# First layer's solve: read masks, gate products and two weight splits moved to GpSimd, and the first token half's reads put ahead of the state product

## The chip, the cores and the metric

One core of a Trainium2 chip runs the whole kernel. The metric is the time on the device in microseconds. The kernel before took 1139.92 us, the median of 3 runs (1139.75 to 1141.16).

## The reference, cut to what matters

The program is a small language model of three blocks on 256 tokens of width 1024, all in float32. The change lies in the first one, an RWKV-7 time mixing layer: 16 heads of 64 channels, each with a state matrix that is updated token by token.

```python
def _rwkv7_step(S, inp):
    r, w, k, v, a, b = inp
    sa = jnp.einsum('bhvk,bhk->bhv', S, a)
    S = S * w[:, :, None, :] + sa[..., None] * b[:, :, None, :] + v[..., None] * k[:, :, None, :]
    y = jnp.einsum('bhvk,bhk->bhv', S, r)
    return S, y
...
    yn = ((y - mean) * lax.rsqrt(var + LNX_EPS)).reshape(B, T, D) * lnx_w + lnx_b
    bonus = (jnp.sum(rh * kh * r_k, axis=-1, keepdims=True) * vh).reshape(B, T, D)
    out = ((yn + bonus) * g).astype(x.dtype)
    return out @ w_o
```

After it come a convolutional feed-forward layer, a latent attention layer with its own feed-forward layer, and a block with grouped attention, a state space branch and a gated feed-forward layer.

## The kernel before, in words

Each engine has its own program, written out by hand in one order; semaphores tie them together. No scheduler moves anything. VectorE is called DVE below, ScalarE ACT, GpSimd POOL, TensorE PE and SyncE SP.

Large weight matrices come through a ring of four tiles of 128 x 2048. A product in near-float32 precision is made of three matmuls, for which each tile is split in two: ACT rounds it to a high part (`split_act`, line 387), and DVE or POOL takes the difference for the low part (`split_lo`, line 393). A tile cannot be used before both are there.

The first layer does not run 256 steps of the scan. It treats the tokens as two halves of 128 and solves triangular systems, head by head:

1. The pair products (line 1172) of keys and queries, for 16 banks of two heads. In each bank one half is masked strictly below the diagonal by DVE (line 1684) and the other half is copied out by ACT (line 1513). Four banks take turns, so PE can be at most four banks ahead of the two. The halves that ACT copies are the reads: how a token's output reads what earlier tokens wrote. They are masked with the diagonal included (`"upto"`), later and in one piece of 128 x 2048 for each half of the tokens: `added_masked` (line 1678) for the tiles W_RB, `read_masked` (line 1729) for the tiles W_RK. All four masks are on DVE.
2. The inverse of the 32 x 32 diagonal blocks, on DVE: 31 steps of two small instructions each (lines 1667 and 1669), each waiting for the one before. Below this is called the recursion. Two splits of the tiles of w_v stand between its steps (`if j == 8 or j == 16`). DVE reaches the masks of line 1684 only after the recursion. The result goes through memory and back (lines 1857 and 1853), into tiles that POOL zeroes first (line 1824).
3. A product with the off-diagonal part (line 1296), then four sweeps of PE (`sweep`, lines 280 and 1313), each followed on DVE by sums (`summed`, lines 1742 and 1745). Between them DVE makes the means of the first right hand side (lines 1724 to 1726), sums of v (lines 1734 and 1735), the bonus terms (`bonus_added`, line 1753) and the gate products (`gated_rest`, lines 1761 and 1762).
4. The state product (lines 1329 and 1330), its turned counterpart (line 1335), the product of both (line 1365), the outputs (`y_bank`, lines 280 and 1355), their norms on ACT, DVE and POOL (`squares`, `variance`, line 1834), gating (`gated_out`) and turning (`o_turn`, line 1343), and then the product with w_o.

The recursion in the code:

```python
            for j in range(BS - 1):
                m, w = j + 1, BS - 1 - j
                outer = solve_tmp[:, 0:m * w].rearrange("p (t s) -> p t s", s=m)
                link(dve, nc.vector.tensor_tensor(outer, spread(y_turned[:, j:j + 1, 0:m], [P, w, m]),
                                                  spread(nd[:, j, j + 1:BS].unsqueeze(2), [P, w, m]), ALU.mult))
                op = nc.vector.tensor_tensor(y_turned[:, j + 1:BS, 0:m], y_turned[:, j + 1:BS, 0:m], outer, ALU.add)
```

In it `nd`, `y_turned` and `outer` (`solve_tmp`, in the tile `stat`) all lie in on-chip memory (SBUF), none in an accumulator bank.

Of the kernel before, what the change touches and what calls it, by code (L numbers as in the profile page):

```python
# [33 lines left out]
P = 128  # L34
# [114 lines left out]
def build(nc, A, const_dram, out):  # L149

    with ExitStack() as ctx:
# [806 lines left out]
        def start_dve(dve):  # L958
# [30 lines left out]
            for g, row in enumerate((3, 4)):  # L989
# [50 lines left out]
         bonus_summed, bonus_copied, n_mm, n_masked, prod_mm, prod_evac, lk_masked, rk_masked) = (  # L1040
            sem(n) for n in ("kk_ready", "kk_summed", "kk_wide", "kk_turned", "cum_ready", "decay_exp", "removal_ready", "keys_ready",
                             "queries_ready", "bonus_ready", "bonus_summed", "bonus_copied", "n_mm", "n_masked",
                             "prod_mm", "prod_evac", "lk_masked", "rk_masked"))
# [24 lines left out]
        Y_BANK = ((5, 2), (6, 7))  # L1068
# [14 lines left out]
        def rwkv_pe(pe):  # L1083
# [255 lines left out]
            def o_turn(a, q):  # L1339

                pe.wait_ge(o_ready, 2 * a + q + 1)
                for c in range(4 * q, 4 * q + 4):
                    mm = nc.tensor.transpose(bank[2 * a + q][:, c % 4 * P:(c % 4 + 1) * P],
                                             toks(W_YC)[:, a, c * P:(c + 1) * P], ident)
                mm.then_inc(o_mm, 1)

            def y_bank(a, q):
                out_bank = bank[Y_BANK[a][q]]
                for h in range(8 * q, 8 * q + 8):
                    cells, hv = out_bank[:, h % 8 * N:(h % 8 + 1) * N], slice(h * N, (h + 1) * N)  # L1350
                    by_columns(cells, rb[a][:, h, :], (u0, u1)[a][:, hv], h == 8 * q, False)
                    mm = by_columns(cells, rk[a][:, h, :], v[:, a, hv], False, a == 0 and h == 8 * q + 7)
                if a == 1:
                    for c in range(4 * q, 4 * q + 4):
                        mm = nc.tensor.matmul(out_bank[:, c % 4 * P:(c % 4 + 1) * P], query[:, c, P:2 * P], s1[:, c, :],
                                              start=False, stop=(c == 4 * q + 3))
                mm.then_inc(ymm, 1)

            pe.wait_ge(rk_masked, 1)
            y_bank(0, 0)  # L1360

# [6 lines left out]
            y_bank(0, 1)  # L1368
            pe.wait_ge(rk_masked, NT)
            pe.wait_ge(u1_ready, 2)  # L1370
# [22 lines left out]
        def rwkv_act(act):  # L1393
# [1958 lines left out]
```

## Time and profile before

| | us |
|---|---|
| median of 3 runs | 1139.92 |
| the profiled execution's own time | 1142.42 |
| its span, first to last instruction | 1140.6 |
| PE busy | 1112.7 (98%) |
| DVE busy | 788.9 (69%) |
| ACT busy | 548.1 (48%) |
| POOL busy | 168.8 (15%) |

PE is busy 98% of the span, so a change that shortens the kernel has to take away idle time of PE or make its matmuls fewer or faster. The rows further down are read like this: times are microseconds from the first instruction, `L393` is line 393 of the kernel, a name such as `arena<-bank,cst` says what is written and from what (`bank` is an accumulator bank; `arena`, `ring`, `stat`, `cst` and `cols` lie in SBUF), `x4` counts instructions merged in one row, and square brackets give the idle time of the engine just before and what ended it.

### The profile page before, as it was taken

What the parts mean: (1) busy time and instruction counts of PE and PEld (TensorE: products, weight loads), DVE (VectorE), ACT (ScalarE), POOL (GpSimd) and SP (SyncE); (2) the same over time, 40 slices, a digit from 0 to 9 for tenths busy, and PEclk for the clock granted to TensorE, in tenths of its full rate; (3) what the DMA queues carried; (4) which work ended last, traced back from release to release, by engine and by line L of the source; (5) the groups of instructions that cost most, each with busy time, mean ns of one, the idle gap of its engine ahead of it and who ended that gap; (6) DMA issues with size and microseconds to landing.
All of it is one profiled execution on the core that took longest, in us unless ns stands there. A gap on an engine that the chain in (4) does not pass through costs nothing.

```text
span 1140.6 us, 20141 instructions
## 1 busy us (share of the span) xinstructions
PE 1112.7 (98%) x8081; PEld 1012.4 (89%) x8081; DVE 788.9 (69%) x1089; ACT 548.1 (48%) x775; POOL 168.8 (15%) x211
## 2 busy tenths in 40 slices
PE   7999988999999999999999999999999999999998
PEld 6997887899998789989999988998779879999986
DVE  6997899677775658857677556686778776344443
ACT  5765454444443557845343354635544445333332
POOL 0132102111111011001111101640000001111100
PEclk9999999999999999999999999999999999999999
DMA  7553352646666566345666664554350546666552
GB/s 224 181 162 111 92 170 60 162 120 182 181 186 235 180 150 151 110 119 154 183 181 179 228 246 125 183 183 148 114 145 25 167 156 159 182 182 179 191 201 74
DMA packets 218389, 181.37 MB, mean 159 GB/s; under 512 B 42705, under 2 KB 196798, under 8 KB 218318
## 3 DMA queue, kind: packets, MB, share of 16 engines
q1 hardware_dynamic: 215566, 171.36, 50.1%
q0 software_dynamic: 2032, 6.88, 1.7%
q10 hardware_dynamic: 720, 2.13, 0.5%
q8 instruction: 50, 0.82, 0.3%
q14 instruction: 21, 0.17, 0.0%
HBM read 177.73 MB, written 2.62 MB: 158 GB/s over the span
## 4 chain that ended last, share of the span: by engine, by line
PE 79%; DVE 13%; DMA 3%; ACT 2%; issue 2%; POOL 1%; SPq 0%; DVEq 0%; POOLq 0%; ACTq 0%
PE bank L272 23%; PE bank L274 22%; PE bank L273 22%; DVE ring L393 2%; PE bank L1172 1%; PE bank L351 1%; ACT arena L387 1%; PE bank L2610 1%; DMA ring<-in_w_out 1%; PE bank L2623 1%; PE bank L2555 1%; DVE arena L1669 1%; PE bank L2577 1%; DVE stat L1667 1%; PE bank L365 1%
## 5 line engine op out<-in xcount | busy, mean ns | idle before, releaser
L272 PE MATMUL bank<-arena,arena 128*128 128x256 f32 (+2 forms) x1868 | 593.5, 318 | 3.0 <-DVE ring L393 2.0
L393 DVE TENSOR_TENSOR ring<-ring,arena 128x2048 fp32r<-128x2048 f32 (+1 forms) x136 | 305.3, 2248 | 155.0 <-ACT arena L387 153.7
L387 ACT ACTIVATE arena<-ring 128x2048 fp32r<-128x2048 f32 (+1 forms) x143 | 269.1, 1884 | 289.0 <-DMA ring<-in_ffn_w_in 109.0
L272 PEld LDWEIGHTS bank<-arena,arena 128*128 128x128 f32 x1868 | 356.0, 191 | 28.9 <-issue 3.2
L273 PE MATMUL bank<-arena,arena 128*128 128x256 f32 (+1 forms) x1308 | 373.3, 285 | 0.0
L274 PE MATMUL bank<-arena,ring 128*128 128x256 f32 x1220 | 345.2, 283 | 0.0
L273 PEld LDWEIGHTS bank<-arena,arena 128*128 128x128 f32 x1308 | 250.8, 192 | 1.1
L274 PE MATMUL bank<-arena,arena 128*128 128x512 f32 (+3 forms) x644 | 239.3, 372 | 0.0
L274 PEld LDWEIGHTS bank<-arena,ring 128*128 128x128 f32 x1220 | 234.1, 192 | 0.0
L273 PE MATMUL bank<-ring,arena 128*128 128x512 f32 (+2 forms) x560 | 216.2, 386 | 0.0
L274 PEld LDWEIGHTS bank<-arena,arena 128*128 128x128 f32 x644 | 121.2, 188 | 20.8
L273 PEld LDWEIGHTS bank<-ring,arena 128*128 128x128 f32 x560 | 105.3, 188 | 19.8
L895 POOL CAST arena<-arena 128x256 f32 (+1 forms) x60 | 23.9, 398 | 265.2 <-DVE arena L872 265.2
L861 DVE TENSOR_SCALAR arena<-bank,cols 128x256 f32<-128x256 f32 x40 | 21.7, 544 | 45.4 <-PE bank L274 45.4
L503 POOL TENSOR_TENSOR stat<-stat 128x1 f32<-128x1 f32 x12 | 6.7, 554 | 279.4 <-DVE stat L498 279.4
L866 DVE SCALAR_TENSOR_TENSOR arena<-bank,cols,arena 128x255 f32<-128x255 f32 x80 | 38.6, 482 | 10.6 <-DVE arena L866 1.6
L897 POOL TENSOR_TENSOR arena<-arena,arena 128x256 f32 (+1 forms) x60 | 44.4, 740 | 9.6 <-POOL arena L895 8.6
L393 POOL TENSOR_TENSOR ring<-ring,arena 128x2048 fp32r<-128x2048 f32 x6 | 27.8, 4634 | 14.3 <-ACT arena L387 14.3
L436 DVE TENSOR_TENSOR arena<-bank,arena 128x512 fp32r<-128x512 f32 x28 | 18.1, 686 | 11.8 <-ACT arena L426 11.8
L470 ACT ACTIVATE unread<-bank 128x512 bf16<-128x512 f32 x12 | 7.2, 598 | 39.1 <-PE bank L274 39.1
L274 PE MATMUL bank<-arena 128*128 128x512 f32 (+2 forms) x76 | 25.5, 336 | 0.0
L872 DVE TENSOR_TENSOR arena<-arena,bank 128x256 f32<-128x256 f32 x60 | 24.9, 415 | 0.0
(342 smaller groups left out, 1329.5 us busy)
## 6 DMA issues: line engine op xcount, KB each, us to landing
ring<-in_ffn_w_in SPq DMA_DIRECT2D x80, 512.0 KB, 5.0
ring<-in_ffn_w_out SPq DMA_DIRECT2D x44, 512.0 KB, 4.4
ring<-in_w_gate_up SPq DMA_DIRECT2D x40, 512.0 KB, 5.0
ring<-in_w_in SPq DMA_DIRECT2D x18, 1024.0 KB, 5.0
ring<-in_a_w_rkv SPq DMA_DIRECT2D x12, 1024.0 KB, 5.1
ring<-in_w_down SPq DMA_DIRECT2D x22, 512.0 KB, 4.0
ring<-in_a_w_o SPq DMA_DIRECT2D x4, 1024.0 KB, 8.2
arena<-in_ffn_w_in SPq DMA_DIRECT2D x8, 512.0 KB, 4.6
```

Source lines behind the costliest of these rows:

```text
L272: nc.tensor.matmul(dst, stationary[0], moving[0], start=start, stop=False)
L273: nc.tensor.matmul(dst, stationary[0], moving[1], start=False, stop=False)
L274: return nc.tensor.matmul(dst, stationary[1], moving[0], start=False, stop=stop)
L351: mm = nc.tensor.transpose(bank[base + 2 * a + q][:, c % 4 * P:(c % 4 + 1) * P], src[:, c * P:(c + 1) * P], ident)
L387: nc.scalar.activation(buf(hi_of(n), 0, w, arena12), ring[:, r, 0:w], ACT.Copy).then_inc(hi_ready, 1)
L393: on.tensor_tensor(ring12[:, r, 0:w], ring[:, r, 0:w], buf(hi_of(n), 0, w, arena12).bitcast(F32), ALU.subtract).then_inc(split_ready, 1)
L436: nc.vector.tensor_tensor(chan(lo, arena12)[at], src, chan(hi, arena12)[at].bitcast(F32), ALU.subtract).then_inc(turn_v, 1)
L861: nc.vector.tensor_scalar(conv, gate, at(it, j, tap[2]), at(it, j, ("ffn_conv_b", f * FC)), ALU.mult, ALU.add).then_inc(conv_step, 1)
L866: nc.vector.scalar_tensor_tensor(conv[:, back:T], gate[:, 0:T - back], at(it, j, tap[i]), conv[:, back:T], ALU.mult, ALU.add).then_inc(con ...
L872: nc.vector.tensor_tensor(gated[seat(j)], gate_act[seat(j)], up, ALU.mult).then_inc(ffn_prod, 1)
L895: nc.gpsimd.tensor_copy(tile_cells(fT_hi, it, j), gated[seat(j)]).then_inc(ffn_hi, 1)
L897: nc.gpsimd.tensor_tensor(tile_cells(fT_lo, it, j), gated[seat(j)], tile_cells(fT_hi, it, j).bitcast(F32), ALU.subtract).then_inc(ffn_done, 1)
```

## The change

Three things are done together.

- To POOL go the splits of the third and fourth tile of w_v, the four read masks (first W_RB, then W_RK), and the four gate products.
- On PE `y_bank(0, 0)` moves ahead of the state product and `y_bank(0, 1)` ahead of the product of line 1365. In the second half's `y_bank` the part that needs `u1` comes last, with a wait of its own.
- ACT and DVE follow that order in the norms, the copies and the splits of w_o. The banks of the outputs and of the turned outputs are renumbered.

```diff
-        Y_BANK = ((5, 2), (6, 7))
+        Y_BANK = ((6, 7), (2, 3))
+        O_TURNED = (0, 1)
...
+            def y_bank(a, q):
+                out_bank = bank[Y_BANK[a][q]]
+                for h in range(8 * q, 8 * q + 8):
+                    by_columns(out_bank[:, h % 8 * N:(h % 8 + 1) * N], rk[a][:, h, :], v[:, a, h * N:(h + 1) * N], h == 8 * q, False)
+                if a == 1:
+                    for c in range(4 * q, 4 * q + 4):
+                        nc.tensor.matmul(out_bank[:, c % 4 * P:(c % 4 + 1) * P], query[:, c, P:2 * P], s1[:, c, :],
+                                         start=False, stop=False)
+                    pe.wait_ge(u1_ready, q + 1)
+                for h in range(8 * q, 8 * q + 8):
+                    mm = by_columns(out_bank[:, h % 8 * N:(h % 8 + 1) * N], rb[a][:, h, :], (u0, u1)[a][:, h * N:(h + 1) * N],
+                                    False, h == 8 * q + 7)
+                mm.then_inc(ymm, 1)
+
             bh, kh = buf(W_TOK, 0, D), buf(W_TOK, D, 2 * D)
             pe.wait_ge(u_sol, STEP_BANKS + 2)
             pe.wait_ge(v_evac, 4 + NT)
+            pe.wait_ge(reads_masked, 3)
+            y_bank(0, 0)
             for h in range(H):
                 lo, c, hv = (h % 2) * N, h // 2, slice(h * N, (h + 1) * N)
                 cells = bank[0][lo:lo + N, c * N:(c + 1) * N]
...
-            def y_bank(a, q):
-                out_bank = bank[Y_BANK[a][q]]
-                for h in range(8 * q, 8 * q + 8):
-                    cells, hv = out_bank[:, h % 8 * N:(h % 8 + 1) * N], slice(h * N, (h + 1) * N)
-                    by_columns(cells, rb[a][:, h, :], (u0, u1)[a][:, hv], h == 8 * q, False)
-                    mm = by_columns(cells, rk[a][:, h, :], v[:, a, hv], False, a == 0 and h == 8 * q + 7)
-                if a == 1:
-                    for c in range(4 * q, 4 * q + 4):
-                        mm = nc.tensor.matmul(out_bank[:, c % 4 * P:(c % 4 + 1) * P], query[:, c, P:2 * P], s1[:, c, :],
-                                              start=False, stop=(c == 4 * q + 3))
-                mm.then_inc(ymm, 1)
-
-            pe.wait_ge(rk_masked, 1)
-            y_bank(0, 0)
-
+            y_bank(0, 1)
             pe.wait_ge(q_in, 2)
             pe.wait_ge(state_ready, 2)
             for c in range(HP):
                 mm = nc.tensor.matmul(bank[3 + c // 4][:, c % 4 * P:(c % 4 + 1) * P], q_turned[:, c, :], s1[:, c, :],
                                       start=True, stop=True)
             mm.then_inc(u1_mm, 1)
-            y_bank(0, 1)
-            pe.wait_ge(rk_masked, NT)
-            pe.wait_ge(u1_ready, 2)
+            pe.wait_ge(reads_masked, 2 * NT)
             y_bank(1, 0)
             o_turn(0, 0)
             y_bank(1, 1)
@@ -1536,14 +1537,6 @@
                 nc.scalar.activation(dst, src, ACT.Copy).then_inc(u_sol, 1)
                 if g == 0:
                     ahead(act, FIRST["w_o"] + 1, split_act)
-            act.wait_ge(u_rhs, sums_before(SWEEPS + 1))
-            act.wait_ge(q_mm, 1)
-            for j in range(2):
-                nc.scalar.activation(q_turned[:, 4 * j:4 * j + 4, :], bank[1 + j][:, :].rearrange("p (c t) -> p c t", t=P),
-                                     ACT.Copy).then_inc(q_in, 1)
-            ahead(act, FIRST["w_o"] + 2, split_act)
-            act.wait_ge(state_mm, 1)
...
             squares(0, 0)
+            act.wait_ge(u_rhs, sums_before(SWEEPS + 1))
+            ahead(act, FIRST["w_o"] + 2, split_act)
+            act.wait_ge(q_mm, 1)
+            for j in range(2):
+                nc.scalar.activation(q_turned[:, 4 * j:4 * j + 4, :], bank[1 + j][:, :].rearrange("p (c t) -> p c t", t=P),
+                                     ACT.Copy).then_inc(q_in, 1)
             squares(0, 1)
+            act.wait_ge(state_mm, 1)
+            ahead(act, LAST["w_o"], split_act)
             squares(1, 0)
...
-                if j == 8 or j == 16:
-                    ahead(dve, FIRST["w_v"] + j // 8 + 1, split_dve)
             op.then_inc(solved, 1)
-
-            def added_masked(a):
-                m = heads(W_RB[a])
-                nc.vector.tensor_tensor(m, m, spread(const("upto").unsqueeze(1), [P, H, P]), ALU.mult)
...
-            dve.wait_ge(prod_evac, PAIR_BANKS)
-            added_masked(0)
-            added_masked(1)
...
-                dve.wait_ge(c_ready, a + 1)
+                dve.wait_ge(c_ready, 2 * (a + 1))
...
-            def read_masked(a):
-                nc.vector.tensor_tensor(heads(W_RK[a]), heads(W_RK[a]), spread(const("upto").unsqueeze(1), [P, H, P]),
-                                        ALU.mult).then_inc(rk_masked, 1)
-
-            read_masked(0)
...
-            def gated_rest(a):
-                g = toks(W_G)[:, a, :]
-                dve.wait_ge(rest_read, a + 1)
-                link(dve, nc.vector.tensor_tensor(rest[a], rest[a], g.rearrange("p (c t) -> p c t", t=P), ALU.mult))
-                nc.vector.tensor_tensor(g, g, buf(W_LNX, 0, D), ALU.mult).then_inc(c_ready, 1)
...
-            gated_rest(0)
             summed(3)
-            gated_rest(1)
             emitted[dve] = FIRST["w_o"]
             dve.wait_ge(split_ready, SPLIT_NO[LAST["w_v"]] + 1)
             ahead(dve, FIRST["w_o"], split_dve)
-            read_masked(1)
             ahead(dve, FIRST["w_o"] + 1, split_dve)
+            variance(0, 0)
...
-            ahead(dve, FIRST["w_o"] + 2, split_dve)
-            variance(0, 0)
+            gated_out(0, 0)
+            variance(0, 1)
             dve.wait_ge(u1_mm, 1)
             for q in range(2):
                 at = slice(q * HALF, (q + 1) * HALF)
                 nc.vector.tensor_tensor(u1[:, at], bank[3 + q][:, :], buf(W_U1, 0, D)[:, at], ALU.add).then_inc(u1_ready, 1)
+            gated_out(0, 1)
+            ahead(dve, FIRST["w_o"] + 2, split_dve)
+            o_lo(0, 0)
+            variance(1, 0)
+            o_lo(0, 1)
+            variance(1, 1)
+            gated_out(1, 0)
             ahead(dve, LAST["w_o"], split_dve)
-            gated_out(0, 0)
-            variance(0, 1)
-            gated_out(0, 1)
-            variance(1, 0)
-            o_lo(0, 0)
-            variance(1, 1)
-            o_lo(0, 1)
-            gated_out(1, 0)
...
+            for n in (FIRST["w_v"] + 2, LAST["w_v"]):
+                pool.wait_ge(split_ready, SPLIT_NO[n])
+                split_pool(pool, n)
+
+            def read_masked(m):
+                nc.gpsimd.tensor_tensor(heads(m), heads(m), spread(const("upto").unsqueeze(1), [P, H, P]),
+                                        ALU.mult).then_inc(reads_masked, 1)
+
+            pool.wait_ge(prod_evac, PAIR_BANKS)
+            read_masked(W_RB[0])
             after_slots(pool, "w_v")
             for m in W_Z:
                 nc.gpsimd.memset(buf(m), 0.0).then_inc(z_zeroed, 1)
+            read_masked(W_RB[1])
             pool.wait_ge(prod_mm, PAIR_BANKS)
             pool.dma_start(buf(W_LNX, 0, D), A["a_lnx_w"][0].partition_broadcast(P)).then_inc(lnx_landed, 16)
             pool.dma_start(buf(W_LNX, D, 2 * D), A["a_lnx_b"][0].partition_broadcast(P)).then_inc(lnx_landed, 16)
             pool.wait_ge(y_saved, 16)
             pool.wait_ge(solved, 2)
             nc.gpsimd.memset(buf(W_U0, D, 2 * D), 0.0).then_inc(s1_zeroed, 1)
+            pool.wait_ge(prod_evac, 2 * PAIR_BANKS)
+            for m in W_RK:
+                read_masked(m)
+            pool.wait_ge(lnx_landed, 32)
+            for a in range(NT):
+                g = toks(W_G)[:, a, :]
+                pool.wait_ge(rest_read, a + 1)
+                nc.gpsimd.tensor_tensor(rest[a], rest[a], g.rearrange("p (c t) -> p c t", t=P), ALU.mult).then_inc(c_ready, 1)
+                pool.wait_ge(c_ready, 2 * a + 1)
+                nc.gpsimd.tensor_tensor(g, g, buf(W_LNX, 0, D), ALU.mult).then_inc(c_ready, 1)
```

The line numbers of the changed kernel differ by one to some twenty from those before. How the instructions stand on two engines, as each kernel issues them:

POOL, from the zeroing of the diagonal blocks to the roots of the norms, before (L1820 and L1824 are memsets, L1834 the roots):

```order
L1820 MEMSET arena 32x16x32 x8
L1824 MEMSET arena 128x2048 x2
L1826 DMA arena<-in_a_lnx_w 128x1024
L1827 DMA arena<-in_a_lnx_b 128x1024
L1830 MEMSET arena 128x1024
L1834 TENSOR_TENSOR stat<-stat 128x8 x4
```

The same place on POOL now (L393 is a split, L1805 a mask, L1827 and L1829 are the gate products):

```order
L1798 MEMSET arena 32x16x32 x8
L393 TENSOR_TENSOR ring<-ring,arena_13 128x2048
L393 TENSOR_TENSOR ring<-ring,arena_9 128x2048
L1805 TENSOR_TENSOR arena<-arena,cst 128x2048
L1812 MEMSET arena 128x2048 x2
L1805 TENSOR_TENSOR arena<-arena,cst 128x2048
L1815 DMA arena<-in_a_lnx_w 128x1024
L1816 DMA arena<-in_a_lnx_b 128x1024
L1819 MEMSET arena 128x1024
L1805 TENSOR_TENSOR arena<-arena,cst 128x2048 x2
L1827 TENSOR_TENSOR arena<-arena 128x8x128
L1829 TENSOR_TENSOR arena<-arena 128x1024
```

Six instructions of 128 x 2048 and four of 128 x 1024 have come to POOL; two splits and one mask stand ahead of the zeroing of the tiles, one mask behind it.

PE, from the turning of the state product's counterpart (L1335) to the last reads before w_o, before:

```order
L1335 MATMUL bank<-cst,arena 128x128 x8
L280 MATMUL bank<-arena 64x64 x32
L1365 MATMUL bank<-arena 128x128 x8
L280 MATMUL bank<-arena 64x64 x64
L1355 MATMUL bank<-arena 128x128 x4
L1343 MATMUL bank<-cst,arena 128x128 x4
L280 MATMUL bank<-arena 64x64 x32
L1355 MATMUL bank<-arena 128x128 x4
```

The same place on PE now (L1352 is what was L1335, L1368 what was L1365, L1330 what was L1355, L1360 what was L1343):

```order
L1352 MATMUL bank<-cst,arena 128x128 x8
L280 MATMUL bank<-arena 64x64 x32
L1368 MATMUL bank<-arena 128x128 x8
L280 MATMUL bank<-arena 64x64 x16
L1330 MATMUL bank<-arena 128x128 x4
L280 MATMUL bank<-arena 64x64 x16
L1360 MATMUL bank<-cst,arena 128x128 x4
L280 MATMUL bank<-arena 64x64 x16
L1330 MATMUL bank<-arena 128x128 x4
```

One `y_bank` of 32 small matmuls has left the place behind the product L1365 (now L1368): `y_bank(0, 0)` stands now ahead of the state product, and `y_bank(0, 1)` where it stood.

## Rows read from the trace of the kernel before

**Rows 1.** Waits of PE, 120 to 200 us: total us, times, longest us.

```profile
PE bank L280 <- DVE arena L1742: 3.9, 3, 2.8
PE bank L1365 <- DVE arena L1784: 2.3, 1, 2.3
PE bank L1343 <- DVE arena L1709: 1.6, 2, 0.9
```

**Rows 2.** Timeline of PE: start, duration, engine, line, operation, tiles, shapes, count.

```profile
113.23 0.47 PE L272 MATMUL bank<-arena,arena 128*128 128x512 f32 x1
...
126.10 2.10 PE L1172 MATMUL bank<-arena 64*128 64x256 f32 x16
129.42 6.44 PE L1172 MATMUL bank<-arena 64*128 64x256 f32 x48 [1.21 <-ACT arena L1513]
...
139.67 7.41 PE L1296 MATMUL bank<-arena 128*128 128x128 f32 x64
...
174.25 0.34 PE L1329 MATMUL bank<-arena 128*64 128x64 f32 x4
...
181.77 3.61 PE L1365 MATMUL bank<-arena 128*128 128x128 f32 x16 [2.35 <-DVE arena L1784]
...
197.10 0.50 PE L272 MATMUL bank<-arena,arena 128*128 128x512 f32 x1 [0.73 <-DVE arena L1714]
```

**Rows 3.** Timeline of DVE over the same stretch.

```profile
102.39 0.28 DVE L1669 TENSOR_TENSOR arena<-arena,stat 128x112 f32<-128x112 f32 x1
...
106.76 2.29 DVE L393 TENSOR_TENSOR ring<-ring,arena 128x2048 fp32r<-128x2048 f32 x1 [0.35 <-ACT arena L387]
...
116.14 2.29 DVE L393 TENSOR_TENSOR ring<-ring,arena 128x2048 fp32r<-128x2048 f32 x1
...
126.80 0.28 DVE L1669 TENSOR_TENSOR arena<-arena,stat 128x112 f32<-128x112 f32 x1
...
128.53 1.41 DVE L1684 TENSOR_TENSOR arena<-bank,cst 128x256 f32<-128x256 f32 x4
...
140.64 0.69 DVE L1724 TENSOR_REDUCE stat<-bank 128x8 f32<-128x512 f32 x1
...
146.76 2.28 DVE L1729 TENSOR_TENSOR arena<-arena,cst 128x2048 f32<-128x2048 f32 x1
...
151.79 3.23 DVE L1753 SCALAR_TENSOR_TENSOR arena<-arena,stat 128x64 f32<-128x64 f32 x16
...
158.52 3.21 DVE L1753 SCALAR_TENSOR_TENSOR arena<-arena,stat 128x64 f32<-128x64 f32 x16
```

**Rows 4.** One stretch: length, busy time of PE, PEld, DVE, ACT, POOL, clock, DMA.

```profile
182.00:184.00 2.00, 2.00 (x10) 2.00 (x11) 2.00 (x2) 0.67 (x2) 0.00 (x0) 0.50 0.00 0
```

**Rows 5.** Timeline of POOL, two of its memsets.

```profile
126.30 3.56 POOL L1824 MEMSET arena<- 128x2048 f32 x2 [24.44 <-PE bank L274]
...
138.84 0.95 POOL L1830 MEMSET arena<- 128x1024 f32 x1 [1.57 <-ACT arena L1516]
```

**Rows 6.** Timeline in the attention layer: POOL, then DVE twice.

```profile
449.81 0.64 POOL L2406 TENSOR_TENSOR arena<-arena,cst 128x256 f32<-128x256 f32 x1 [2.71 <-ACT arena L2180]
...
449.04 2.14 DVE L2326 TENSOR_TENSOR arena<-arena 32x256 f32<-32x256 f32 x4
...
463.55 1.76 DVE L2326 TENSOR_TENSOR arena<-arena 32x256 f32<-32x256 f32 x4
```

**Rows 7.** Timeline in the last block: POOL, then DVE.

```profile
724.05 9.23 POOL L393 TENSOR_TENSOR ring<-ring,arena 128x2048 fp32r<-128x2048 f32 x2 [11.72 <-ACT arena L387]
...
727.70 1.03 DVE L2816 TENSOR_SCALAR arena<-arena 128x20 f32<-128x20 f32 x1
```

**Rows 8.** Timeline ahead of the pair products: POOL, then DVE.

```profile
82.24 6.51 POOL L1080 TENSOR_TENSOR arena<-arena,arena 128x2048 fp32r<-128x2048 f32 x1 [15.07 <-DVE arena L1649]
...
82.07 2.28 DVE L1652 TENSOR_TENSOR arena<-arena 128x2048 f32<-128x2048 f32 x1
85.13 1.62 DVE L1657 TENSOR_TENSOR arena<-bank,cst 128x256 f32<-128x256 f32 x4 [0.78 <-PE bank L1172]
```

More of the change, by code:

```diff
@@ L1039, in build @@
         (kk_ready, kk_summed, kk_wide, kk_turned, cum_ready, decay_exp, removal_ready, keys_ready, queries_ready, bonus_ready,
[L1040 removed]
+         bonus_summed, bonus_copied, n_mm, n_masked, prod_mm, prod_evac, lk_masked, reads_masked) = (
             sem(n) for n in ("kk_ready", "kk_summed", "kk_wide", "kk_turned", "cum_ready", "decay_exp", "removal_ready", "keys_ready",
                              "queries_ready", "bonus_ready", "bonus_summed", "bonus_copied", "n_mm", "n_masked",
[L1043 removed]
+                             "prod_mm", "prod_evac", "lk_masked", "reads_masked"))
         (n_saved, nd_landed, solved, y_saved, z_zeroed, z_landed, cleared, tok_mm, tok_evac, u_mm, u_rhs, u_sol,
@@ L1342, in o_turn @@
                 for c in range(4 * q, 4 * q + 4):
[L1343 removed]
+                    mm = nc.tensor.transpose(bank[O_TURNED[q]][:, c % 4 * P:(c % 4 + 1) * P],
                                              toks(W_YC)[:, a, c * P:(c + 1) * P], ident)
                 mm.then_inc(o_mm, 1)
[L1347 to L1360 removed]
+            y_bank(0, 1)
             pe.wait_ge(q_in, 2)
@@ L1538, in rwkv_act @@
                     ahead(act, FIRST["w_o"] + 1, split_act)
-            act.wait_ge(u_rhs, sums_before(SWEEPS + 1))
-            act.wait_ge(q_mm, 1)
-            for j in range(2):
-                nc.scalar.activation(q_turned[:, 4 * j:4 * j + 4, :], bank[1 + j][:, :].rearrange("p (c t) -> p c t", t=P),
-                                     ACT.Copy).then_inc(q_in, 1)
-            ahead(act, FIRST["w_o"] + 2, split_act)
-            act.wait_ge(state_mm, 1)
-            ahead(act, LAST["w_o"], split_act)
             def squares(a, q):
@@ L1555, in o_evac @@
                 nc.scalar.activation(chan(W_OT, arena12)[:, 4 * q:4 * q + 4, a * P:(a + 1) * P],
-                                     bank[2 * a + q][:, :].rearrange("p (c t) -> p c t", t=P), ACT.Copy).then_inc(o_in, 1)
+                                     bank[O_TURNED[q]][:, :].rearrange("p (c t) -> p c t", t=P), ACT.Copy).then_inc(o_in, 1)
             squares(0, 0)
+            act.wait_ge(u_rhs, sums_before(SWEEPS + 1))
[4 more added lines that the diff above has]
+                                     ACT.Copy).then_inc(q_in, 1)
             squares(0, 1)
+            act.wait_ge(state_mm, 1)
+            ahead(act, LAST["w_o"], split_act)
             squares(1, 0)
@@ L1713, in o_lo @@
                 at = (slice(None), slice(4 * q, 4 * q + 4), slice(a * P, (a + 1) * P))
-                nc.vector.tensor_tensor(chan(W_OT_LO, arena12)[at], bank[2 * a + q][:, :].rearrange("p (c t) -> p c t", t=P),
+                nc.vector.tensor_tensor(chan(W_OT_LO, arena12)[at], bank[O_TURNED[q]][:, :].rearrange("p (c t) -> p c t", t=P),
                                         chan(W_OT, arena12)[at].bitcast(F32), ALU.subtract).then_inc(o_split, 1)
```

## The prediction

> **What bounds the kernel now.** I read four views. First the busy times: PE is busy 98% of the span, so almost everything before and after this layer is a stream of matmuls that the change only shifts. Second, the waits of PE in the stretch of the solve [rows 1]: 3.9 us for the sums after the sweeps (2.8 of it once), 2.3 for the scaled state, 1.6 for the gated outputs. With the waits written into the timeline (1.21 at the pair products, 0.73 ahead of w_o) [rows 2] this is 9.8 us: 1.2 + 3.9 + 2.35 + 1.6 + 0.7. Third, the clock: after the wait of 2.35 the granted clock was 0.50 between 182 and 184, the lower level, 1.2 GHz [rows 4], and the 16 records of the next product took 3.61 [rows 2]; at the upper level they would take half, 1.8. So 11.6 us is the most that hiding all waits can bring here. Fourth, DVE's timeline, to see who makes PE wait. Until 128.53 it runs the recursion and two splits [rows 3], and PE, four banks ahead, stands from 128.20 (126.10 + 2.10) to 129.42 [rows 2]. Then masks, means and bonus terms hold up the sums.
>
> **What two engines do to one another in memory.** The change puts POOL's large instructions beside the recursion, so what counts is whether DVE can run beside them. Three places show it.
>
> - Four equal instructions of DVE with both inputs in SBUF take 1.76. Where POOL's L2406 (0.64, inputs in SBUF too) ran among them they took 2.14, 0.38 more [rows 6]. The third of them begins at 449.92 (449.04 + 2 x 0.44), POOL's instruction ends at 450.45: they had 0.53 in common, and 0.38 of it was lost. POOL itself got in at once although DVE's instructions stand back to back.
> - A scalar instruction of DVE on 20 elements, SBUF to SBUF, took 1.03 and ended at 728.73, when the first of POOL's two splits ended (724.05 + 9.23/2 = 728.67) [rows 7]. A two-input instruction of 112 elements takes 0.28 [rows 3].
> - POOL's split L1080 took 6.51 where others take 4.6 (9.23/2) [rows 7]. DVE's L1652, two inputs in SBUF, ran from 82.07 to 84.35 at its start: 6.5 - 4.6 = 1.9 of the 2.1 shared. The masks L1657 behind it read a bank and one SBUF input, and took 1.62 for four beside POOL [rows 8].
>
> So an instruction that reads two SBUF inputs and one of POOL that reads SBUF take turns, whole instructions at a time. A memset of POOL does not do it: the step at 126.80 took 0.28 beside the memsets of 126.30 to 129.86, as its mirror image at 102.39 without [rows 3, 5].
>
> The Trainium skill states this as a rule (SBUF — State Buffer, Who interferes with whom): a DVE instruction with two SBUF inputs contends with a GpSimd instruction that reads SBUF, not with one that only writes, and the loser blocks for the whole instruction. By that rule, the trace agrees. Were it bandwidth that is shared, the recursion would slow down a little and the kernel would come out near the last rival below.
>
> **Part by part.** Both inputs of every step of the recursion lie in SBUF, and so do those of the bonus terms; the sums and the masks of line 1684 read a bank.
>
> 1. *Splits on POOL.* DVE's split began at 106.76, as soon as ACT had the high part [rows 3]. POOL takes it then, for 4.6, to 111.4; PE wants it at 113.23 [rows 2], so no wait. The next ends about 116.3; before it ended at 118.4 (116.14 + 2.29) [rows 3], so no wait either. The mask of W_RB[0] follows at once. It has the size of a split and reads a broadcast second input; L2406, its nearest relative, takes 0.64 for 256 elements, which is 2.5 ns each at most, against 2.3 in a split. I take 4.6, with 6.5 as the upper end [rows 8]. It ends at 121.2.
> 2. *The recursion.* At 106.41 (106.76 less its wait of 0.35) it had 128.53 - 106.76 - 2 x 2.25 = 17.3 us before it. Until 121.2 DVE gets one instruction in at each change of POOL's, three of 0.4: 1.2. So 16.1 are left. From 121.2 to 129.9 it runs free (8.7), past the memsets, which wait for the end of w_v on PE and so stay where they are [rows 5]. Then the mask of W_RB[1] takes 4.6, and a last piece of 7.1 (one step slips in at its start) brings the end to 141.8 instead of 128.53: 13.3 late, in spite of 4.5 us of splits taken away.
> 3. *Pair products.* PE still does four banks and then stands from 128.20. They end 13.3 later. A wait of 14 us is followed by the lower clock if one of 2.35 is: 1.8 more, as above. They ended at 135.86 (129.42 + 6.44), now at 151.0: +15.1.
> 4. *Means and bonus terms.* The memset of 138.84 stood 3.0 behind the end of the pairs and holds the two masks of W_RK back to 154.9 [rows 5]: 154.9 to 159.5 and 159.6 to 164.3. The two read masks of W_RB (2 x 2.28, by the row of L1729) are gone from DVE, so the four means begin at 152.0. Each has one small scalar instruction, like that of rows 7; in the third and the fourth it meets a mask, waits to 159.5 and to 164.3, and the last mean is there at 165.0 rather than 6.1 (146.76 - 140.64) after 152.0. From there to the end of the first bonus terms it was 6.0 (155.02 - 149.04) [rows 3]: 171.0.
> 5. *Sweeps.* PE: 151.0 + 3.8 (139.67 - 135.86) + 7.4 = 162.2. A sweep without waits takes (174.25 - 147.08 - 3.9)/4 = 5.8 [rows 1, 2]. The first waits 0.7 for the last mean and ends at 168.7. The first sum is there 0.7 after 171.0, so the second sweep begins at 171.7 and ends at 177.5. The sums take 3.5 (158.52 - 155.02), to 174.5; the first gate products on POOL, two of 2.4, run from 171.1 to 175.9 and keep the second bonus terms (3.2) back to 179.1; the third sweep begins at 179.8. Two sweeps of 5.8: 191.4, before 174.25.
> 6. *Outputs.* They took 22.85 to 197.10. The new order puts 2.1 of reads into the place where ACT evacuates and DVE scales the state, and the rest beside norms and gates. DVE's queue there then has nothing that is late: the scaled state at about 5.7 after the sweeps, PE there at 7.3. So the waits go, 2.35 + 1.6 + 0.7, and with them the lower clock, 1.8; I leave 0.4 for what doesn't fit. 22.85 - 4.65 - 1.8 + 0.4 = 16.8. POOL has only its small roots here. The product with w_o begins at 191.4 + 16.8 = 208.2 rather than 197.1.
>
> That is +11.1. All behind it is PE's stream and moves with it. The profiled execution took 1142.42 (span 1140.6) and would take 1153.5; it lies 2.5 above the median of the runs, from which the sum gives 1139.92 + 11.1 = 1151.0.
>
> **Rivals.**
>
> *A milder block.* If DVE's small scalar instructions are not held and the clock stays up: pairs end at 149.3, first sweep at 166.3; the bonus terms still wait for the masks (to 162.6) and end at 165.8, so the second sweep waits 0.2, the third 2.3 as above; sweeps end at 186.2, w_o begins at 203.0: +5.9, 1145.8. For it: only one row shows such a scalar instruction held. Against: that row [rows 7], and 14 us is six times the wait that lowered the clock.
>
> *Larger masks.* Each at 6.5 in place of 4.6 adds 1.9 four times, of which some 6 on the path: 1157. Against: L2406.
>
> *No block: the gain is real.* If the steps of 0.2 to 0.4 pass between POOL's reads, the recursion ends 4.5 earlier, the pairs wait for nothing, means and sums come in time, and all waits go: -9.8 - 1.8 + 0.4 = -11.2, 1128.7. It is decided in the recursion: behind it some 10 us are won less 2 to 5 of new waits, so the kernel is faster if the recursion ends less than 5 to 8 us late, that is, if no more than one or two of POOL's four instructions hold it up. For it: the two instructions of rows 6 are larger than most steps, and no row shows a POOL split beside two-input instructions of DVE. Against: in rows 6 a chain just like the recursion was held.
>
> **How the numbers follow.** Full block 0.56, milder 0.21, larger masks 0.05, no block 0.14, something between 0.04. The time is that of the full block, 1151. Its own range is 1147 to 1155. The range for all goes from 1140 to 1157 and leaves out the case without a block and the tips. A difference of 0.2%, 2.3 us, is about what a measurement can tell from none. Faster by more: 0.17; within it: 0.02; slower: 0.81.
>
> **What the new profile would show.** The step of the recursion that meets POOL's first split takes over 4 us instead of 0.4, three or four times; the first mask of DVE's pairs begins near 142; PE has a wait of some 14 us there and a clock of 0.50 behind it; from the end of the sweeps to w_o it is about 17. I am wrong if the steps keep their 0.2 to 0.4 beside POOL's splits, or if the recursion ends before 135.

## The result and the profile after

The changed kernel takes 1150.14 us, the median of 4 runs (1149.93 to 1151.29). The kernel before, run beside it, takes 1140.04 (4 runs, 1139.75 to 1141.16). The ratio is 1.0085 with a 95% interval of 1.0074 to 1.0097: it is slower, by 10.1 us. The forecast was 1151.0.

| | before | after |
|---|---|---|
| the profiled execution's own time | 1142.42 | 1151.29 |
| its span | 1140.6 | 1149.5 |
| PE busy | 1112.7 (98%) | 1114.8 (97%) |
| DVE busy | 788.9 (69%) | 795.6 (69%) |
| POOL busy | 168.8 (15%) | 205.6 (18%) |

The page of the changed kernel, its line of busy times:

```profile
PE 1114.8 (97%) x8081; PEld 1015.1 (88%) x8081; DVE 795.6 (69%) x1079; ACT 547.7 (48%) x775; POOL 205.6 (18%) x221
```

DVE has 10 instructions fewer (1079, not 1089): two splits, four masks and four gate products that take 18.6 us in all (2 x 2.29, 4 x 2.28, 4 x 1.22). And yet it is busy 6.7 us longer. Time in which an instruction is held counts as busy, so some 25 us of holding are in that number.

PE's waits from 100 to 215 us in the changed kernel (in all, times, longest), to be set beside [rows 1]:

```profile
PE bank L1173 <- ACT arena L1514: 13.5, 1, 13.5
PE bank L280 <- DVE arena L1729: 3.3, 2, 2.7
PE bank L1314 <- DVE arena L1718: 0.4, 1, 0.4
```

The waits for the scaled state and for the gated outputs are gone. A wait of 13.5 at the pair products stands in their place. The timelines of DVE and then of POOL in the changed kernel show where it comes from (start, duration, engine, line, operation, tiles, shapes, count, idle time before and its releaser):

```profile
105.25 4.66 DVE L1668 TENSOR_TENSOR stat<-arena 128x207 f32<-128x207 f32 x1
109.94 4.65 DVE L1670 TENSOR_TENSOR arena<-arena,stat 128x207 f32<-128x207 f32 x1
114.63 4.67 DVE L1668 TENSOR_TENSOR stat<-arena 128x220 f32<-128x220 f32 x1
119.34 0.39 DVE L1670 TENSOR_TENSOR arena<-arena,stat 128x220 f32<-128x220 f32 x1
...
129.65 4.56 DVE L1668 TENSOR_TENSOR stat<-arena 128x220 f32<-128x220 f32 x1
134.25 0.39 DVE L1670 TENSOR_TENSOR arena<-arena,stat 128x220 f32<-128x220 f32 x1
...
140.44 1.41 DVE L1679 TENSOR_TENSOR arena<-bank,cst 128x256 f32<-128x256 f32 x4
...
153.66 0.49 DVE L1717 TENSOR_SCALAR stat<-stat 128x8 f32<-128x8 f32 x1
...
155.50 3.13 DVE L1717 TENSOR_SCALAR stat<-stat 128x8 f32<-128x8 f32 x1
...
159.99 3.15 DVE L1717 TENSOR_SCALAR stat<-stat 128x8 f32<-128x8 f32 x1
...
173.32 4.48 DVE L1740 SCALAR_TENSOR_TENSOR arena<-arena,stat 128x64 f32<-128x64 f32 x16
```

```profile
105.00 9.36 POOL L393 TENSOR_TENSOR ring<-ring,arena 128x2048 fp32r<-128x2048 f32 x2 [3.53 <-ACT arena L387]
114.32 4.74 POOL L1805 TENSOR_TENSOR arena<-arena,cst 128x2048 f32<-128x2048 f32 x1
125.85 3.56 POOL L1812 MEMSET arena<- 128x2048 f32 x2 [6.79 <-PE bank L274]
129.36 4.61 POOL L1805 TENSOR_TENSOR arena<-arena,cst 128x2048 f32<-128x2048 f32 x1
...
153.17 0.95 POOL L1819 MEMSET arena<- 128x1024 f32 x1 [1.46 <-ACT arena L1517]
154.09 9.02 POOL L1805 TENSOR_TENSOR arena<-arena,cst 128x2048 f32<-128x2048 f32 x2
...
172.42 2.36 POOL L1829 TENSOR_TENSOR arena<-arena 128x1024 f32<-128x1024 f32 x1
```

Each of POOL's first three instructions meets one step of the recursion (a step is here one instruction of it). The step, 0.38 or 0.39 for the same shape when nothing runs beside it, takes 4.66, 4.65 and 4.67 and ends with POOL's instruction: the first at 109.91, POOL's first split at 105.00 + 9.36/2 = 109.68; the third at 119.30, POOL's mask at 119.06. Beside the memsets from 125.85 the steps keep 0.40 to 0.43. The mask at 129.36 holds a fourth step for 4.56. Four steps lost some 17 us, two splits of 2.29 were saved, and the first mask of the pairs is at 140.44 instead of 128.53 [rows 3]. The same happens to two small scalar instructions of the means (0.17 when free): they end at 158.63 and 163.14, with POOL's two masks at 158.60 and 163.11. These have one input in SBUF, not two, and a memset is enough to hold one: the scalar instruction at 153.66 takes 0.49 and ends at 154.15, POOL's memset of 128 x 1024 at 154.12.

PE's timeline in the changed kernel, to be set beside [rows 2]:

```profile
125.72 2.10 PE L1173 MATMUL bank<-arena 64*128 64x256 f32 x16
141.32 8.96 PE L1173 MATMUL bank<-arena 64*128 64x256 f32 x48 [13.50 <-ACT arena L1514]
...
161.43 2.09 PE L280 MATMUL bank<-arena 128*64 128x64 f32 x64
...
170.47 3.27 PE L280 MATMUL bank<-arena 128*64 128x64 f32 x64 [2.72 <-DVE arena L1729]
173.67 4.19 PE L1314 MATMUL bank<-arena 128*128 128x128 f32 x32
178.46 2.09 PE L280 MATMUL bank<-arena 128*64 128x64 f32 x64 [0.60 <-DVE arena L1729]
...
190.03 2.09 PE L280 MATMUL bank<-arena 128*64 128x64 f32 x64
...
206.47 0.48 PE L272 MATMUL bank<-arena,arena 128*128 128x512 f32 x1
```

And five of its stretches (length; busy PE, PEld, DVE, ACT, POOL; granted clock; DMA share; GB/s):

```profile
128.00:130.00 2.00, 0.00 (x0) 0.00 (x0) 1.86 (x5) 0.00 (x0) 2.00 (x2) 1.00 0.00 0
130.00:141.00 11.00, 0.00 (x0) 0.00 (x0) 10.35 (x22) 0.11 (x1) 3.97 (x1) 0.50 0.00 0
...
141.00:147.00 6.00, 5.68 (x26) 5.40 (x28) 2.51 (x8) 2.69 (x8) 0.00 (x0) 0.50 0.56 143
...
171.00:174.50 3.50, 3.50 (x58) 3.38 (x55) 3.50 (x6) 2.78 (x12) 3.42 (x2) 0.51 1.01 413
...
190.00:206.50 16.50, 16.50 (x370) 15.37 (x369) 12.97 (x19) 8.35 (x12) 3.58 (x3) 1.00 0.25 67
```

From the end of the sweeps (190.03) to w_o (206.47) PE has no wait and the upper level of the clock (1.00, 2.4 GHz): 16.4 us, where it took 22.85. The product with w_o begins 206.47 - 197.10 = 9.4 late. The profiled executions differ by 8.9 in their own times, the medians by 10.1; the profiled execution of before lay 2.4 above its median, that of after 1.15.

### The profile page after: what moved, and what is told of

Read it like the earlier page. It is cut to its first block, busy times and chain, and to the rows that moved or that the text cites. A ratio compares the mean times of both kernels' runs of the same rounds, so it can differ in the third digit from the quotient of the medians.

```text
span 1149.5 us, 20140 instructions
## 1 busy us (share of the span) xinstructions
PE 1114.8 (97%) x8081; PEld 1015.1 (88%) x8081; DVE 795.6 (69%) x1079; ACT 547.7 (48%) x775; POOL 205.6 (18%) x221
## 4 chain that ended last, share of the span: by engine, by line
PE 81%; DVE 12%; ACT 2%; DMA 2%; issue 2%; POOL 1%; SPq 0%; DVEq 0%; POOLq 0%; ACTq 0%
PE bank L272 23%; PE bank L274 22%; PE bank L273 22%; DVE stat L1668 2%; PE bank L1173 2%; DVE ring L393 1%; DVE arena L1670 1%; PE bank L280 1%; PE bank L351 1%; PE bank L2609 1%; PE bank L365 1%; ACT arena L387 1%; DMA ring<-in_w_out 1%; PE bank L2622 1%; PE bank L2554 1%
## 5 line engine op out<-in xcount | busy, mean ns | idle before, releaser
L393 DVE TENSOR_TENSOR ring<-ring,arena 128x2048 fp32r<-128x2048 f32 (+1 forms) x134 | 300.7, 2247 | 155.9 <-ACT arena L387 155.3
L897 POOL TENSOR_TENSOR arena<-arena,arena 128x256 f32 (+1 forms) x60 | 44.3, 738 | 10.1 <-POOL arena L895 9.2
L393 POOL TENSOR_TENSOR ring<-ring,arena 128x2048 fp32r<-128x2048 f32 x8 | 37.0, 4631 | 18.0 <-ACT arena L387 17.9
L1173 PE MATMUL bank<-arena 64*128 64x256 f32 x128 | 20.1, 444 | 13.6 <-ACT arena L1514 13.5
L1173 PEld LDWEIGHTS bank<-arena 64*128 64x128 f32 x128 | 16.9, 216 | 16.3 <-ACT arena L1514 13.9
```

What stands on the lines that cost most here:

```text
L393: on.tensor_tensor(ring12[:, r, 0:w], ring[:, r, 0:w], buf(hi_of(n), 0, w, arena12).bitcast(F32), ALU.subtract).then_inc(split_ready, 1)
L897: nc.gpsimd.tensor_tensor(tile_cells(fT_lo, it, j), gated[seat(j)], tile_cells(fT_hi, it, j).bitcast(F32), ALU.subtract).then_inc(ffn_done, 1)
L1173: mm = nc.tensor.matmul(bank[4 + l % 4][:, i * T:(i + 1) * T].rearrange("p (x t) -> p x t", t=P), left[at], both_sides[lo:lo + N, :, h // ...
```

## The experiments

The theory: every POOL instruction that reads SBUF holds any DVE instruction whose two inputs both lie in SBUF, for POOL's whole length, and this in the recursion is the loss; the new order of the outputs is a gain by itself. The rivals: another part (the order, the gate products) costs; holding comes from POOL's writing or its mere activity; the cost is the lower clock and not the holding. The median of before beside the first four kernels was 1140.81 (16 runs, 1139.11 to 1142.19), beside the last three (splits back, PE kept busy, masks placed) 1140.88 (15 runs, 1139.47 to 1144.05). The changed kernel itself was timed beside 1140.04, so a difference between groups carries up to 0.8 of that.

### Only the splits

The kernel before, with nothing but the two splits of w_v moved:

```diff
-                if j == 8 or j == 16:
-                    ahead(dve, FIRST["w_v"] + j // 8 + 1, split_dve)
...
+            for n in (FIRST["w_v"] + 2, LAST["w_v"]):
+                pool.wait_ge(split_ready, SPLIT_NO[n])
+                split_pool(pool, n)
```

> The kernel before, with nothing changed but the two splits of w_v (third and fourth tile), which POOL makes beside the recursion. Theory (turns: a DVE instruction with two SBUF inputs and a POOL instruction that reads SBUF exclude each other, whole instructions at a time): two steps of the recursion take 4.6 to 4.7 each, the recursion ends 2 x 4.65 - 4.5 = 4.8 us later than before, near 133, PE stands some 5 us longer at the pair products, the clock falls to its lower level there (about 2 more), and the kernel takes 1146 to 1147. Rival (bandwidth is shared, steps only get a little longer): the recursion ends some 2 to 4 us earlier than before and the kernel takes 1139 to 1140. Rival (the loss of the changed kernel comes from the new order behind the sweeps, not from POOL): 1140.

Measured: 1146.01 (4 runs, 1145.53 to 1146.61), ratio 1.0045 (1.0028 to 1.0062). DVE and PE of this kernel:

```profile
106.03 4.72 DVE L1669 TENSOR_TENSOR arena<-arena,stat 128x220 f32<-128x220 f32 x1
110.78 4.68 DVE L1667 TENSOR_TENSOR stat<-arena 128x231 f32<-128x231 f32 x1
```

```profile
132.46 8.03 PE L1172 MATMUL bank<-arena 64*128 64x256 f32 x48 [5.14 <-ACT arena L1513]
```

Two splits hold two steps. 4.6 us of work taken from DVE make the kernel 5.2 slower: the wait at the pairs grows from 1.21 to 5.14, and the lower clock behind it makes 6.44 into 8.03.

### The new order without POOL

The kernel before, with only the new order of the outputs on PE, ACT and DVE. Against the changed kernel this is (the four gate products go back in the same way, between and behind the last sums):

```diff
+                if j == 8 or j == 16:
+                    ahead(dve, FIRST["w_v"] + j // 8 + 1, split_dve)
...
+            def read_masked(m):
+                nc.vector.tensor_tensor(heads(m), heads(m), spread(const("upto").unsqueeze(1), [P, H, P]),
+                                        ALU.mult).then_inc(reads_masked, 1)
```

> The kernel before, with nothing changed but the order behind the sweeps (the first half's reads ahead, the banks, and the norms, copies and splits of w_o that follow); all masks, gate products and splits of w_v stay on DVE, the second W_RK mask between the first two splits of w_o. Theory: the order alone takes away the waits behind the sweeps and the lower clock with them, 6.0 of the 22.85 us between the sweeps and w_o; the waits between the sweeps stay (3.9). 1134. Rival (the order brings nothing or costs, since DVE is late with the scaled state once the mask stands in its queue): 1138 to 1141.

Measured: 1136.83 (7 runs, 1136.18 to 1137.44), ratio 0.9965 (0.9954 to 0.9976), and PE's waits, in this kernel:

```profile
PE bank L280 <- DVE arena L1739: 3.9, 3, 2.8
PE bank L1368 <- DVE arena L1782: 1.3, 1, 1.3
```

The order gains 4.0, less than was expected: here DVE still has a mask of W_RK, 2.28, between two splits of w_o ahead of the scaled state, and 1.3 of that wait stays (and 0.3 ahead of w_o). So the order isn't the loss, and the parts on POOL cost 1150.1 - 1136.8 = 13.3 between them.

### The masks written, not read

The changed kernel with both masks of W_RB replaced by POOL writing zeros of the same size, in instructions as long as a mask together. It leaves these masks out, and the values of W_RB with them.

```diff
+            def written(m):
+                told = NT * NB + 1 + 2 * W_RB.index(m)
+                for i in range(2):
+                    nc.gpsimd.memset(buf(m), 0.0).then_inc(cleared, 1)
+                    pool.wait_ge(cleared, told + i + 1)
+                nc.gpsimd.memset(buf(m, 0, D), 0.0).then_inc(reads_masked, 1)
...
-            read_masked(W_RB[0])
+            written(W_RB[0])
...
-            read_masked(W_RB[1])
+            written(W_RB[1])
```

> The changed kernel, but the two masks of W_RB on POOL are replaced by memsets of about the same length (4.5 us each), which write the tile and read nothing; so the reads of these tiles are zero. Theory of turns, as POOL's memsets did nothing to the steps in the profile: only the two splits hold the recursion, which ends about 9.2 us earlier than in the changed kernel, near 131; the wait at the pair products shrinks from 13.5 to about 4.5 and the kernel takes 1140 to 1141. Rival (any work of POOL on SBUF holds DVE's two-input instructions, or POOL's and DVE's writes collide): the recursion ends near 140 as in the changed kernel, and it takes 1150.

Measured: 1142.54 (10 runs, 1141.52 to 1144.85), ratio 1.002 (1.0011 to 1.003). POOL and DVE of this kernel:

```profile
114.54 3.69 POOL L1807 MEMSET arena<- 128x2048 f32 x2
118.29 0.95 POOL L1809 MEMSET arena<- 128x1024 f32 x1
```

```profile
130.97 1.41 DVE L1679 TENSOR_TENSOR arena<-bank,cst 128x256 f32<-128x256 f32 x4
```

With 4.6 us of writing in the same place, no step is held; two are, by the splits (4.69 and 4.68). The recursion ends 9.5 earlier than with the masks. Writing by POOL doesn't hold the steps, reading does, and the reading of two masks costs 7.6 of the kernel's time. The time is 1.5 above the end of what was expected: the wait of 5.15 at the pairs is followed by 8.95 for what takes 6.44 at the upper level.

### The masks with one input

The changed kernel with the two masks of W_RB as plain copies onto themselves, so POOL reads one tile and not two. It leaves the masking out.

```diff
+            def copied(m):
+                nc.gpsimd.tensor_copy(buf(m), buf(m)).then_inc(reads_masked, 1)
...
-            read_masked(W_RB[0])
+            copied(W_RB[0])
...
-            read_masked(W_RB[1])
+            copied(W_RB[1])
```

> The changed kernel, but the two masks of W_RB on POOL are replaced by copies of the tile onto itself, which read one SBUF input; so these reads are not masked. The nearest row is POOL's cast of 128x256 at 0.40, against 0.74 for two inputs, so a copy of 128x2048 should take 2.5 to 3.2. Theory of turns, if reading one input is enough: one step of the recursion per copy is held for the copy's length, the recursion ends 2 x (4.6 - 2.8) = 3 to 4 us earlier than in the changed kernel, and the kernel takes 1146 to 1147. Rival (only two-input instructions of POOL hold DVE): as with memsets, the recursion ends near 131 and the kernel takes 1140 to 1141.

Measured: 1145.59 (4 runs, 1144.87 to 1146.43), ratio 1.0043 (1.0026 to 1.0059). POOL and DVE of this kernel:

```profile
116.03 2.06 POOL L1805 COPY arena<-arena 128x2048 f32<-128x2048 f32 x1
```

```profile
116.37 1.97 DVE L1670 TENSOR_TENSOR arena<-arena,stat 128x231 f32<-128x231 f32 x1
```

The step still waits to the copy's end, but the copy is over in 2.06 rather than 4.6. The second copy, of 1.95, holds another step, for 1.91. The recursion ends at 135.61, 4.8 earlier than with the masks, where 3 to 4 was expected: the copies were expected at 2.5 to 3.2. So one input is enough to hold DVE, and the price is POOL's duration.

### The splits back on DVE

The changed kernel with the two splits back between the steps of the recursion, so that of POOL's reads the masks alone would lie beside it:

```diff
+                if j == 8 or j == 16:
+                    ahead(dve, FIRST["w_v"] + j // 8 + 1, split_dve)
...
-            for n in (FIRST["w_v"] + 2, LAST["w_v"]):
-                pool.wait_ge(split_ready, SPLIT_NO[n])
-                split_pool(pool, n)
```

> The changed kernel with its two splits of w_v back on DVE, between the steps of the recursion; the masks and gate products stay on POOL. Theory of turns: POOL's first mask is free to start as soon as the diagonal blocks are zeroed, near 101, and holds one step for 4.6, the second mask another; the recursion ends 9 later than in the kernel before, near 137.5, about 3 earlier than in the changed kernel, so 1147 (adding up with the splits alone: each instruction of POOL costs its 4.6, each split moved gives 2.2 back). Rival (what holds DVE is the splits, through the tiles of the ring that both touch): the recursion ends near 128.5 and the kernel takes 1135 to 1137.

Measured: 1140.59 (10 runs, 1139.37 to 1141.4), ratio 0.9992 (0.9983 to 1.0002): 6 us less than expected. PE's waits, then DVE, then POOL of this kernel:

```profile
PE bank L280 <- DVE arena L1731: 3.3, 2, 2.7
PE bank L272 <- DVE ring L393: 2.1, 1, 2.1
```

```profile
101.56 4.69 DVE L1670 TENSOR_TENSOR arena<-arena,stat 128x87 f32<-128x87 f32 x1
...
134.46 1.62 DVE L1681 TENSOR_TENSOR arena<-bank,cst 128x256 f32<-128x256 f32 x4 [0.64 <-PE bank L1173]
```

```profile
133.31 4.55 POOL L1804 TENSOR_TENSOR arena<-arena,cst 128x2048 f32<-128x2048 f32 x1
```

The first mask now ran at 101.55 and held one step. No split on POOL was there to do it, so the rival is out. The held step made DVE's second split of w_v late (120.02 rather than 116.14), PE waited 2.1 for it, and the lower clock followed there (0.50 from 124 to 126). So w_v ended later, and POOL's memsets, which wait for w_v, and the second mask moved from the recursion to behind its end (first mask of the pairs at 132.41). There it meets masks that read a bank, and holds nothing: those take 1.62, as in the kernel without POOL's masks. The expectation had added up masks at fixed places. Where POOL's instructions fall decides, and an instruction in a chain of waits doesn't stay where it was.

### PE kept busy through its wait

The changed kernel with 54 small matmuls that nobody uses (108 records in the profile) ahead of the fifth bank of the pairs, so that PE works through most of its wait, while DVE and POOL do what they did:

```diff
+        KEEP = 54
...
+                if l == 4:
+                    pe.wait_ge(v_evac, 4)
+                    keep_busy(pe, KEEP)
```

> The changed kernel, and PE multiplies the unit matrix by itself 54 times while it waits at the pair products (12.5 of the 13.5 us; the products go to a bank that nobody reads). It prices the lower clock behind the wait. Theory: the 12 pair products behind the wait took 8.96 instead of 6.44 for the clock alone, so they take 6.4 to 6.6 here with a granted clock of 1.00, and the kernel gains 2.5: 1147.6. Rival (they took longer for the masks and copies behind them, whatever the clock): 1150.

Measured: 1149.78 (4 runs, 1148.13 to 1151.19), ratio 1.0072 (1.0049 to 1.0095). PE of this kernel:

```profile
127.14 12.32 PE L365 MATMUL bank<-cst 128*128 128x128 f32 x108
140.85 6.44 PE L1174 MATMUL bank<-arena 64*128 64x256 f32 x48 [1.38 <-ACT arena L1518]
...
167.51 2.08 PE L280 MATMUL bank<-arena 128*64 128x64 f32 x64 [2.73 <-DVE arena L1733]
...
175.48 2.87 PE L280 MATMUL bank<-arena 128*64 128x64 f32 x64 [2.12 <-DVE arena L1733]
178.28 4.60 PE L1318 MATMUL bank<-arena 128*128 128x128 f32 x32
```

The twelve banks take 6.44 at a clock of 1.00 instead of 8.96 at 0.50: the lower clock costs 2.5 there, and the rival (the masks and copies behind them) is out. Little of these 2.5 reaches the end: 0.4 between the medians, 1.2 if each kernel is set against its own runs of before, where 2.5 was expected. It isn't lost at once. POOL's masks, the sums and the third sweep all come 3.0 earlier than in the changed kernel (175.48 rather than 178.46), of which 0.6 was there before the pairs began. But now the clock falls at the third sweep, behind a wait of 2.12, and 2.87 + 4.60 stand for what takes 2.09 + 3.84: 1.5 more, with no wait behind it to take that up. In the changed kernel the same loss, at the second sweep, only shortened the third wait. So the lower clock was moved rather than removed, and its whole price stays open. But with the clock up at the pairs the kernel is still 8.9 slower than before: the larger part of the loss is the holding.

### The masks placed where they hold little

The changed kernel with splits and gate products on DVE, the masks of W_RB on POOL only after the recursion, and each mask of W_RK after the bonus terms of its half:

```diff
+            pool.wait_ge(solved, 1)
+            pool.wait_ge(prod_evac, PAIR_BANKS)
+            for m in W_RB:
+                read_masked(m)
...
             for a in range(NT):
-                g = toks(W_G)[:, a, :]
                 pool.wait_ge(rest_read, a + 1)
...
+                read_masked(W_RK[a])
```

> A version meant to beat both: the new order behind the sweeps; splits of w_v and gate products on DVE (the first behind the last sums, the second behind the second split of w_o); the four masks on POOL, but where DVE reads banks: W_RB after the recursion, beside the masks of line 1684, W_RK[0] after the first bonus terms, beside the sums, W_RK[1] after the second. Theory of turns: the recursion ends as before (128.5), the means lose up to 2 us to the second mask but have 4.5 less ahead of them, the second bonus terms lose about 1; the waits between the sweeps shrink from 3.9 to under 1 and those behind them go with the lower clock: -3 - 6.4 = -9.5 against the kernel before, 1131. Rival (any mask on POOL costs its time on DVE, wherever it is): the sweeps wait as before and it takes 1135 or more.

Measured: 1131.26 (5 runs, 1130.49 to 1131.41), ratio 0.991 (0.9892 to 0.9927). PE's waits, DVE and POOL of this kernel:

```profile
PE bank L1173 <- ACT arena L1514: 1.2, 1, 1.2
PE bank L280 <- DVE arena L1731: 0.5, 1, 0.5
```

```profile
126.90 1.41 DVE L1681 TENSOR_TENSOR arena<-bank,cst 128x256 f32<-128x256 f32 x4
...
136.08 1.24 DVE L1719 TENSOR_SCALAR stat<-stat 128x8 f32<-128x8 f32 x1
```

```profile
128.24 9.05 POOL L1812 TENSOR_TENSOR arena<-arena,cst 128x2048 f32<-128x2048 f32 x2
```

The two masks of W_RB run beside the bank masks of the pairs and hold only one scalar instruction (1.24 instead of 0.17). The first mask of W_RK holds one of the second bonus terms: they take 4.23 instead of 3.23. PE's waits in the whole stretch are 1.7 instead of 9.8. This kernel is 9.6 us faster than before and 18.9 faster than the change as it was made, from which it differs in the places of the masks and also in having splits and gate products on DVE. Two comparisons are closer. With the splits back on DVE and the masks where the change has them in the program it took 1140.59, 9.3 more; there the gate products were on POOL too. With the new order alone, and all of this on DVE, it took 1136.83, 5.6 more.

## Why the prediction was right, and where it missed

The forecast of 1151.0 is 0.9 above the median. By its own steps:

- *Splits on POOL.* 9.36 for two, by 4.6 each forecast. POOL began at 105.00, 1.75 earlier than forecast, because ACT's high part came earlier in this execution. The forecast's sum had a slip: three instructions of 4.6 from 106.76 end at 120.6, not at 121.2.
- *The mask of W_RB.* Taken as 4.6, measured 4.74 and 4.61. The rival with 6.5 is out: it never took more than 4.74.
- *The recursion.* Three held steps and a fourth, one instruction between any two of POOL's, the memsets harmless: all as forecast. Its end was forecast at 141.8 and was 140.44: POOL's first three instructions, having started earlier, were over at 119.06 rather than 121.2, with two more steps of 0.4 still to come. The rival without a block is refuted by each of the four steps; the experiment that writes instead of reading shows that it is the reading.
- *Pair products.* The wait was forecast as about 14 and was 13.50. The step that missed is the clock term: 1.8 forecast, 2.5 measured. It was taken from the 16 records behind a wait of 2.35 [rows 2, 4], which were read a little too high even there, since the same 16 take 2.05 at a clock of 1.00 in the kernel with the masks placed: 3.61 - 2.05 = 1.6. In the changed kernel the granted clock stayed at 0.50 to 147.0, 5.7 after PE resumed. PE was 14.4 behind at the end of the pairs, 15.1 forecast: the early start hides the undersized term.
- *Means and bonus terms.* The masks of W_RK were forecast at 154.9 and 159.6, and ran from 154.09 to 163.11. Both scalar instructions were held, 3.13 and 3.15, and the milder rival, in which they pass, is refuted; its other condition, a clock that stays up, wasn't met either.
- *Sweeps.* The wait for the last mean was 0.39 (0.7 forecast), before the second sweep 2.72 (3.0), before the third 0.60 (2.3). A second step missed here: after the 2.72 the lower clock came (0.51 from 171.0 to 174.5), and that sweep took 3.27 + 4.19 instead of 2.09 + 3.84, 1.5 more, which the sum doesn't have. The slow sweep used up most of the third wait. The two errors nearly cancel because DVE, not PE, set the pace there: the second bonus terms were held by the first gate products, as forecast. They ended at 177.80, where 179.1 was forecast, because POOL's gate products were over at 174.78 and not at 175.9, and then 15 of the 16 instructions were left, not all. End of the sweeps: 191.4 forecast, 190.03 measured.
- *Outputs.* 16.8 forecast, 16.4 measured, no waits and a clock of 1.00. The experiment with the order alone shows the size of this gain: 4.0, with 1.3 of the wait for the scaled state still in it.
- *The sum.* +11.1 forecast at w_o, +9.4 in the profile, +10.1 in the medians. The profiled execution was forecast at 1153.5 and took 1151.29, 2.2 less. That the median comes as near as 0.9 is partly luck: the medians differ by 1.2 more than the profiled executions do.

The Trainium skill (SBUF — State Buffer, Who interferes with whom) holds the loser of such a conflict for the whole of the other's instruction and exempts a GpSimd instruction that only writes. By that rule, the trace agrees for the steps of the recursion: 4.56 to 4.67 where 0.38 or 0.39 is usual, and none of it beside memsets.

So the mechanism of the forecast is shown, by taking the reading away (7.6 us come back), by adding two splits on POOL and nothing else (5.2 us are lost), and by moving the masks (PE's waits fall to 1.7, and 5.6 us are won over the same masks on DVE). What the gate products on POOL cost wasn't measured apart from the rest; in the profile they hold the second bonus terms, 4.48 instead of 3.22.

## What to carry to other kernels

Don't move work from VectorE to GpSimd by counting VectorE's busy time: look at what VectorE runs at that moment. If it is a chain of small instructions from SBUF to SBUF, each large GpSimd instruction that reads SBUF makes one of them last as long as itself, here 4.6 us for a split that took VectorE 2.3. Beside VectorE instructions that read a bank, GpSimd's work cost nothing, and its memsets cost nothing beside the chain. Give such a placement a wait of its own (here on the end of the chain), since without one a delay elsewhere moves it to another neighbour, as one held step did in the kernel with the splits back.

## What was not expected of the hardware

- A memset of POOL holds no two-input step, but it holds the small scalar instruction of the means, which takes 0.17 otherwise: 0.48 to 0.51 in five kernels and 0.66 in the one with the masks placed, each time to the memset's end.
- The same wait is not always followed by the lower clock. After 2.72 at the second sweep it fell in the changed kernel, after 2.73 with the masks written or copied or the splits back, and after 2.80 with the splits alone; in the kernel before (2.8), in the one with the order alone (2.81) and in the one with PE kept busy (2.73) it did not. In these three it had not fallen earlier in the stretch; in the other five it had, at the pairs or, in the one with the splits back, in w_v, after a wait of 2.1. That goes together in all eight, but no run varies it alone, so the reason is open.
- How long the lower level lasts differs: behind a wait of 5.14 twelve banks took 8.03 in one kernel, behind 5.15 they took 8.95 in another, and behind 8.38 they took 8.23.
- In the changed kernel the clock was already at the lower level from 130 on, while PE stood; it stopped at 127.8 and resumed at 141.32.
- A copy of 128 x 2048 with one input takes POOL 2.0; with two inputs it takes 4.6.
